# Late convolution tiles that wait for 33 of 34 dot products instead of 31

### Which function is being tuned?

```python
def peer_ffn(xm, wq, keys, u_tab, v_tab):      # 128 experts per token: 8 heads x top 16
    ...                                        # eid, g: expert indices and softmax gates
        u = jnp.take(u_tab, eid, axis=0)
        a = jax.nn.gelu(jnp.einsum('cd,ced->ce', xc, u), approximate=False)
        coef = (g * a.astype(jnp.float32)).astype(xc.dtype)
        return jnp.einsum('ce,ced->cd', coef, jnp.take(v_tab, eid, axis=0))

def short_conv_mixer(xm, w_in, conv_w, w_out):
    h = xm @ w_in
    bg, cg, hv = h[..., :D_CONV], h[..., D_CONV:2 * D_CONV], h[..., 2 * D_CONV:]
    u = cg * hv
    L = u.shape[1]
    up = jnp.pad(u, ((0, 0), (1, 1), (0, 0)))
    conv = up[:, 0:L] * conv_w[0] + up[:, 1:L + 1] * conv_w[1] + up[:, 2:L + 2] * conv_w[2]
    return (bg * conv) @ w_out

# in reference(), for layer i:
    x = x + mod[2] * y
    xf = modulate(rmsnorm(x, norm_ffn[i]), mod[3], mod[4])
    x = x + mod[5] * peer_ffn(xf, peer_wq[i], peer_keys[i], peer_u[i], peer_v[i])
```

### What was edited?

SyncE's wait ahead of the fifth `cin_t` tile is for `NT - 1` = 33 dots instead of `NT - 3` = 31 (`NT` is 34, `CIN_EARLY` is 4).

```diff
             for k in range(CIN_TILES):
                 if k == CIN_FIRST:
 
                     stream("mod4")
                 if k == CIN_EARLY:
 
-                    e.wait_ge(S["dots"], NT - 3)
+                    e.wait_ge(S["dots"], NT - 1)
                 e.dma_start(big[:, k * TILE:(k + 1) * TILE], cin_t[k]).then_inc(S[f"cin_landed{k // TPW}"], 16)
             stream("mod5")
```

### What does the profiler show before the change?

The page is one execution under the profiler, slowest core; times in us unless marked ns, Lnnn a source line. Parts: engine busy times, 40 slices in busy tenths (PEclk is TensorE's granted clock), DMA queues, the critical chain, the costliest instruction groups (busy, mean ns, idle before and its releaser), DMA issues.

```text
span 492.6 us, 5110 instructions; the slowest of 8 cores (484.4 to 492.6 us)
## 1 busy us (share of the span) xinstructions
PE 386.0 (78%) x1898; PEld 150.0 (30%) x1898; DVE 236.4 (48%) x511; ACT 91.4 (19%) x239; POOL 71.4 (14%) x95
## 2 busy tenths in 40 slices
PE   3767999999999788678788987389769576776773
PEld 1203375724482321311111211123345222222220
DVE  0334125878777326376457643212328566533443
ACT  3200010134230220222112211200013022111111
POOL 4000000000000002133232330000100422322330
PEclk9955987886556776566765557569876755555555
DMA  8999999999999999999999999999999999999993
GB/s 234 339 345 343 336 349 344 329 343 349 331 278 284 305 347 341 341 339 339 345 322 336 342 330 334 345 339 341 321 343 342 269 320 347 345 330 341 345 341 124
DMA packets 23101, 160.30 MB, mean 325 GB/s; under 512 B 2564, under 2 KB 2948, under 8 KB 4260
## 3 DMA queue, kind: packets, MB, share of 16 engines
q1 hardware_dynamic: 13428, 90.76, 55.2%
q0 software_dynamic: 9648, 69.21, 41.6%
HBM read 159.83 MB, written 0.13 MB: 325 GB/s over the span
## 4 chain that ended last, share of the span: by engine, by line
DMA 42%; PE 35%; issue 8%; DVE 7%; SPq 3%; ACT 2%; another core or an unknown queue 1%; ACTq 0%; POOLq 0%; DVEq 0%
DMA ring<-uv,index 27%; DMA ring<-mod_t 13%; PE PS L845 5%; PE PS L556 4%; PE PS L601 4%; DVE ring L1385 3%; SPq L388 3%; DMA ring<-uv,halves 2%; PE PS L685 2%; PE PS L658 2%; PE PS L738 2%; PE PS L717 1%; PE PS L714 1%; PE PS L731 1%; PE PS L524 1%
## 5 line engine op out<-in xcount | busy, mean ns | idle before, releaser
L845 PE MATMUL PS<-ring,coef 128*32 128x256 f32 (+1 forms) x392 | 89.3, 725 | 61.1 <-ACT coef L1070 33.2
L1385 DVE CUSTOM_DVE_ANT_0 ring<-ring,PS 128x1024 f32<-128x1024 f32 x66 | 80.6, 1221 | 103.4 <-DMA ring<-uv,index 85.4
L497 POOL DMA_INDIRECT ring<-uv,index x65 | 61.5, 946 | 347.9 <-DVE index L1330 216.3
L1065 ACT ACTIVATE gelus<-dots 128x1 f32<-128x1 f32 x66 | 13.4, 203 | 174.4 <-DVE dots L1385 174.4
L845 PEld LDWEIGHTS PS<-ring,coef 128*32 128x32 f32 (+1 forms) x392 | 12.5, 137 | 104.4 <-ACT coef L1070 55.4
L832 PE MATMUL PS<-x_rows,pick_two 98*128 98x512 f32 x64 | 37.9, 694 | 0.0
L524 PE MATMUL PS<-ring,scol 128*32 128x512 f32 (+1 forms) x192 | 28.2, 709 | 10.9 <-DMA ring<-mod_t 10.9
L832 PE MATMUL PS<-x_rows,pick_row 98*128 98x512 f32 x68 | 34.9, 610 | 0.0
L832 PEld LDWEIGHTS PS<-x_rows,pick_row 98*128 98x128 f32 x68 | 14.8, 270 | 44.1 <-issue 35.6
L556 PE MATMUL PS<-big,xf 128*34 128x512 f32 (+1 forms) x128 | 22.5, 570 | 1.5 <-DVE xf L1302 1.5
L832 PEld LDWEIGHTS PS<-x_rows,pick_two 98*128 98x128 f32 x64 | 15.8, 305 | 24.6 <-issue 24.5
(11 more groups left out here) (255 smaller groups left out, 450.3 us busy)
## 6 DMA issues: line engine op xcount, KB each, us to landing
ring<-mod_t SPq DMA_DIRECT2D x37, 1024.0 KB, 19.0
big<-cin_t SPq DMA_DIRECT2D x12, 1024.0 KB, 19.9
big<-mod_t SPq DMA_DIRECT2D x11, 1024.0 KB, 19.6
ring<-wout_t SPq DMA_DIRECT2D x4, 1024.0 KB, 9.7
ring<-wq_t SPq DMA_DIRECT2D x4, 1024.0 KB, 8.0
ring<-cout_t SPq DMA_DIRECT2D x4, 1024.0 KB, 33.5
big<-wq_t SPq DMA_DIRECT2D x4, 1024.0 KB, 31.3
ring<-win_t SPq DMA_DIRECT2D x3, 1024.0 KB, 33.1
```

The lines of the kernel that those rows point to most:

```text
L497: g.indirect_dma_start(ring[slot][:], None, uv[layer], bass.IndirectOffsetOnAxis(ap=index[:, group, col:col + 1], axis=0))\
L845: ins = mm(PS[rows_ * h:rows_ * h + count, 2, 0:cols], band[:, NT - 1 - col:NT - 1 - col + count], ring[TOKEN_AT[n][0]][:, D + h * cols:D ...
L1065: ch(act(gelus[:, n:n + 1], dots[:, n:n + 1], ACT.Gelu))
L1385: v_.tensor_tensor_reduce(out=first, in0=first, in1=PS[:, b:b + 2, :].rearrange("p b t -> p (b t)"), scale=1.0, scalar=0.0, op0=ALU.mult, ...
```

### How fast was the old version?

| what | us |
|---|---|
| time, median of 3 runs | 494.0 (493.44 to 494.93) |
| the profiled execution's own time | 494.4 |
| span of its slowest core (core 1) | 492.6 |
| spans of the 8 cores | 484.4 to 492.6 |
| TensorE busy | 386.0 (78%) |
| VectorE busy | 236.4 (48%) |
| ScalarE busy | 91.4 (19%) |
| GpSimd busy | 71.4 (14%) |
| DMA | 160.30 MB, mean 325 GB/s |

### What was predicted before the run?

The prediction took the DMA queues, working off a long backlog, to bound the kernel where the change acts. It summed 494.0 + 1.2 (engines short of work) - 0 (earlier last dot) = 495.2 us, range 492.8 to 497.8.

### What happened to the run time?

Run time stayed within half a per cent, up by 0.47%.

| what | before | after |
|---|---|---|
| time, median of 20 runs each | 493.34 us (491.67 to 496.54) | 495.76 us (494.34 to 500.88) |
| ratio, 95% interval | | 1.0047 (1.0034 to 1.0061) |
| the profiled execution's own time | 494.4 us | 494.87 us |
| span of its slowest core | 492.6 us (core 1) | 493.1 us (core 2) |

The kernel became 2.4 us slower. Some executions of any kernel here are slow on the cores of one die; they are left out of every ratio (of the 20 after, the one of 500.88 us).

The account below looks back on a forecast made before the run.

Parts of the forecast that it names:

- the queue's backlog: Hardware DMA queue before the second layer's norm: its bytes set the end; last mod tile issued at 323.90 us, landing 33.54 later.
- the last dot comes 3.8 us sooner: Last gathers left alone: last dot starts near 307.4 us, but the mod tile ends the wait at 357.49, so 0 saved.
- the engines are short of work: DMA engines between tile issue at about 305.6 us and first new tile: 0 to 2.5 us, likeliest 1.2, shifting the backlog.
- The 1.8 us until the gather lands: Time left to the only remaining gather when the tiles are issued; some of it completion rather than data.
- the start of the new transfers: Time until the first late tile flows after its issue; counted only within the 0 to 2.5 us gap.
- the strongest way to the other side: Not slower: gather's packets cover the start, backlog stays, idle 1.03 us and warmer TensorE clock give a little, near 493.3 us.
- 0.47 for no change: Whole kernel: chance 0.47 that the time stays within 0.3%.
- 0.38 for slower: Whole kernel: chance 0.38 that it is slower by over 0.3%.

### Why the prediction came out right, and what in it was too small

The main cause: with the wait for 33 dot products (one token's each), SyncE issues the next weights when the last gather has all but moved its bytes (0.05 to 0.17 MB left on the eight cores; 0.07 MB, 0.2 us of work, on the slowest), and on that core the new tiles' first bytes move 2.4 us after the issue. The DMA engines run dry, come back at less than their full rate, and as the kernel lives off them from there on, the shortfall appears in the time. Over 296 to 320 us the eight cores moved 302 GB/s on average instead of 341, which is 2.7 us short; TensorE's work on the last tile of the modulation set `mod5`, the gate of what follows, began 2.4 us later, counted from the 31st dot; the kernel is 2.4 us slower.

- Said: what bounds the kernel here is the queue's backlog; its gate is the last `mod5` tile, issued at 324 us and landing 33 us later. Right. After the change that tile was issued at 324.5 us, landed 34.2 us later, and ended TensorE's wait of 2.0 us on the slowest core.
- Said: the last dot comes 3.8 us sooner, and nothing of it is saved. Right. It came 9.3 us after the 31st dot instead of 13.1, mean of eight cores. With a wait for 32 dots, where it comes 9.9 us after the 31st and the engines stay busy, the time was that of before (ratio 1.0007, interval 0.9985 to 1.0029).
- Said: the engines are short of work for 0 to 2.5 us, likeliest 1.2, and this shifts all that follows. The mechanism was right, and the term was too small, by half: the measured cost is 2.4 us. The 1.8 us until the gather lands were taken to be partly data; on the slowest core they held 0.2 us of work for the engines, spread over the first 1.0 us, and then 0.8 us in which nothing moved before the dot began. And the start of the new transfers was given no length of its own: their first bytes came 0.9 to 1.1 us after the issue on four cores and 2.2 to 2.6 us on the others. The gap on one core was partly made up by another's higher rate: in the mean of the eight cores the bytes were 1.45 us short by 308 us, close to the 1.2. The other 1.27 us were lost in 308 to 320 us, with the engines busy but slower, and for that the prediction had no term. That 1.2 came near the dry part alone is in part luck.
- Said, as the strongest way to the other side: the gather's remaining packets cover the start. They do so with a wait for 32 dots (1.0007), where 0.86 to 1.18 MB of gathers are left at the issue, not with one for 33.
- The predicted 495.2 us was for a kernel before at 494.0; its 20 runs gave 493.34. The measured 495.76 lies in the range of 492.8 to 497.8, but part of that nearness comes from the base: the predicted step was 1.2 us, the measured one 2.4. The chances, 0.47 for no change and 0.38 for slower, put too little on slower.

How the cause was shown: a wait for 34 dots cost 5.7 us, with 5.4 us of bytes short, as nearly all of the further delay is dry. Three of the eight tiles issued after 31 dots and the rest after 33 brought the time back (1.0007), though the transfers behind them were issued 11.8 us after the 31st dot instead of 5.9 (means of eight cores); so it is not late issue that costs, but an empty queue. The rival was TensorE's clock: behind its waits for DMA it ran at 1.2 GHz. Small matrix products in those waits brought it to 2.4 GHz (16 matmuls in 1.07 us for 1.93). They gained 1.1 us with the wait for 31 and 0.6 to 0.9 us with that for 33 (the second not clear of zero), and left 0.50% between the two (0.2 to 0.8% by an estimate from the two intervals). And with a wait for 32 dots all eight cores were at the lower clock at the last `mod5` tile, as with that for 33, and the time was that of before.

The Trainium skill, "DMA: Bandwidth & Descriptors", in the section on the anatomy of one DMA, says that most of a transfer's fixed cost of about 2 us is the wait for the confirmation of the last write, not data. The trace shows such a wait, but a shorter one: the last data of the gather moved at 303.9 us, and its dot began at 304.66, 0.8 us later.

Not settled: nearly half of the shortfall comes after the dry time. In 308 to 314 us the cores moved 292 GB/s on average with their engines busy for nearly all of it (core 2: share 1.02, 287 GB/s), where they moved 344 before; in 314 to 320 us 317, and 335 from 320 to 326. Why the restart is slow was not tried, nor what the dry time would cost without it.

### What carries over to other kernels?

Where one stream of transfers follows another and the DMA engines are the bound, issue the next stream while the old one still has more bytes to move than the start of the new one takes. Here 0.86 to 1.18 MB left was enough, and 0.05 to 0.17 MB was not; first bytes up to 2.6 us after the issue would need 0.9 MB at 340 GB/s, by estimate. Don't measure that by when the consumer of the old stream runs: all but 0.07 MB were through 1.8 us before it. Giving the last gathers the engines to themselves is worth nothing as long as the next gate is behind the new stream. And while the last tile waited 34 us in the backlog, issuing the transfers behind three early tiles about 6 us late cost nothing, but an empty queue did.

### What did the runs show of the hardware?

- From the issue of direct transfers, with nothing else of their queue under way, to their first bytes took 0.9 to 1.1 us on four cores (1, 3, 4, 6) and 2.2 to 2.6 us on the other four (2.2, 2.4, 2.2, 2.6 on cores 0, 2, 5, 7) after the change. In each pair of neighbours the later one waited longer. With the wait for 34 it was 0.9 to 1.0 us on four cores, 1.4 on one and 2.5 on three, and there too the longer wait was the later core's in each pair. The Trainium skill, "DMA: Bandwidth & Descriptors", section "Latency and other measured facts", puts the first byte of this path at about 600 ns; the shortest time here is half as long again and the longest four times that, and the measurements decide here.
- The dry time is partly shared out between cores. With all cores loading, each gets about 340 GB/s; while core 5 was at 194, core 4 moved 412, and core 1 moved 404 while core 0 was at 203. The Trainium skill, "HBM Reference", in its specifications, says that two cores share the bandwidth of one HBM domain and that a core alone gets well above its share; the trace agrees with cores 0 and 1, and 4 and 5, as such pairs. When the change was run once more, cores 4 and 5 were short together (247 and 251 GB/s), and the three that moved over 365 (0, 3 and 6) each had a neighbour at 208 to 228. So a short gap on one core is partly used by its neighbour, and what counts is the mean over both.
- 7 small matmuls in TensorE's waits for DMA made the kernel before 0.22% faster (interval 0.02 to 0.42%). From the last `mod5` tile's start to the head queries took 7.66 us at the lower clock (after, core 2: 358.76 to 366.42) and 5.96 us with the products (356.08 to 362.04, with the wait for 33). Before, without products, it is 5.96 us on core 1, whose clock was high there, and 7.65 on core 4, whose clock was low.
